# A hybrid decoder layer: a new order for the opening, with matmuls of ones between the first transposes

## The diff under test

The lists of the opening are reordered on all engines. TensorE gets 4, 3, 2 and 2 matmuls of ones (512 columns each) behind the four first transposes, and f0 to f3 stand ahead of v0; queries come sooner and gates last. The value projection waits for its second half of weights only at its fifth matmul. The fifth block of x is asked for once the second part of w_in has landed; three of the four parts of w_out are asked for once the tenth block of x has landed. The squares of the first four norms go to a buffer of their own; the constants are loaded and worked out behind the first norms; two loads of x for the residual go to the end of the opening's list.

```diff
--- before.py
+++ after.py
@@ -40,25 +40,26 @@
 WIN_AFTER = (1, 3, 3, 3, 3, 3, 3, 3, 2, 3, 3)
 IN_TILE = {"f": 0, "g": 2, "j": 4, "q": 6}
 CHUNKS_EARLY = 12
+WARM = (4, 3, 2, 2)
 
 
 
 FIRST = {
     "pe": """
-T-4 T-3 T-2 T-1 f0 f1 v0 v1 q0 q1 f2 T0 T1 v2 f3 v3 j0 j1 j2 ak q2 j3 g0 g1 T2 g2 T3 g3 av q3
+T-4 W0 T-3 W1 T-2 W2 T-1 W3 f0 f1 f2 f3 v0 v1 v2 v3 q0 q1 T0 q2 j0 q3 j1 T1 j2 ak j3 T2 av g0 T3 g1 g2 g3
 """,
     "act": """
-n-4 n-3 n-2 n-1 T-4 T-2 f0 f1 v0 v1 n0 n1 e0 e1 f2 v2 f3 v3 T0 e2 j0 j1 j2 T1 n2 ak n3 fx e3 j3 g0
-g1 T2 g2 T3 g3
+n-4 n-3 n-2 n-1 T-4 T-2 Y f0 f1 e0 f2 v0 e1 v1 v2 n0 f3 v3 e2 T0 n1 j0 e3 j1 T1 j2 n2 ak j3 T2 n3 fx
+g0 T3 g1 g2 g3
 """,
     "dve": """
-c-4 c-3 c-2 c-1 T-3 T-1 b0 b1 c0 c1 q0 q1 b2 b3 fx q2 c2 c3 q3 av
+c-4 c-3 c-2 c-1 T-3 T-1 Y b0 b1 b2 c0 q0 q1 b3 q2 c1 fx q3 c2 c3 av
 """,
     "pool": """
-L0 L1 L8 L9 L6 L7 L4 L5 L10 b0 b1 b2 L2 L3 b3 O0 O1 O2 O3
+L0 L1 L8 L9 L6 L7 L4 L5 L10 b0 b1 L2 L3 b2 b3 O0 O1 O2 O3
 """,
     "sp": """
-l-6 l-5 l-4 l-3 l-2 l-1 l0 k0 w4 l1 k1 w5 l2 k2 k3 l3
+l-6 l-5 l-4 l-3 l-2 l-1 k0 k1 l0 k2 l1 k3 l2 l3 w4 w5
 """,
 }
 
@@ -251,6 +252,10 @@
         return ("wout", n)
     if kind in ("Wg", "Wu"):
         return ("wb", kind[1], n)
+    if kind == "W":
+        return ("warm", n)
+    if kind == "Y":
+        return ("consts",)
     if kind == "P":
         return ("pre", 3 * t + n)
     return (NAMES[kind], t, n)
@@ -340,6 +345,8 @@
     kind, key = piece[0], piece[1:]
     if kind in DENSE:
         end = {"f": "zs", "g": "gsil", "j": "aq", "q": "qt", "v": "vt", "ak": "ak", "av": "av", "out": "hadd", "ot": "ote"}[kind]
+        if kind == "f" and key[0] == 0 and key[1] >= 2:
+            return [((BANK_H1, BANK_O)[key[1] - 2], (end,) + key)]
         if kind == "out" and key[0] == NST - 1:
             return [(BANK_A[key[2]], (end,) + key)]
         if kind == "out" and key[0] == NST - 2 and key[1] == 3:
@@ -412,13 +419,13 @@
     bank = {}
     bank_free = {}
     held = {}
-    dense = 0
+    dense = 2
     for piece in plan["pe"]:
         mine = banks_of(piece, dense)
         bank[piece] = [b for b, _ in mine]
         bank_free[piece] = [held.get(b) for b, _ in mine]
         held.update(mine)
-        if piece[0] in DENSE:
+        if piece[0] in DENSE and piece[:3] not in (("f", 0, 2), ("f", 0, 3)):
             dense += 1
     for piece in plan["pe"]:
         if piece[0] == "down" and piece[4] > 0:
@@ -540,6 +547,7 @@
         tmp4 = cns[:, 24:28]
         lnoml = cns[:, 28:32]
         nhalf = cns[:, 32:33]
+        squares = PT[:, 0, 0:2, :].rearrange("p a b -> p (a b)")
         hgw = cst[:, C_HGW:C_HGW + 1]
         bk = cst[:, C_BK:C_BK + 1]
         convw = cst[:, C_CW:C_CW + 66].rearrange("p (c j) -> p c j", j=3)
@@ -616,6 +624,9 @@
                     for c in range(KC):
                         ins = eng.transpose(out=pv[:, c, :], in_=ub[:, c * P:(c + 1) * P], identity=ident[:])
                     ins.then_inc(sems["utp"], 1)
+                elif kind == "warm":
+                    for i in range(WARM[key[0]]):
+                        mm(ps[1][:, 0:512], lhsT=ones[:], rhs=vaug[:].rearrange("p a b c -> p (a b c)")[:, 0:512], start=True, stop=True)
                 elif kind in ("f", "g", "j", "q"):
                     t, h = key
                     w = IN_TILE[kind] + h // 2
@@ -652,10 +663,9 @@
                 elif kind == "v":
                     t, s = key
                     line.wait_ge(*turned(0, t, s))
-                    line.wait_ge(s_wi[8], 16)
-                    line.wait_ge(s_wi[9], 16)
                     bank_wait(piece)
                     for kc in range(KC):
+                        line.wait_ge(s_wi[8 + kc // 4], 16)
                         wt = wi[8 + kc // 4][:].rearrange("p (a b) -> p a b", b=512)
                         ins = mm(ps[bank[piece][0]][:, 0:512], lhsT=uT[t % 2][:, kc, s * P:(s + 1) * P], rhs=wt[:, kc % 4, :], start=(kc == 0), stop=(kc == KC - 1))
                     ins.then_inc(sems["proj"], 1)
@@ -764,22 +774,25 @@
         def scalar_program(eng):
             line = Line(eng)
             act = eng.activation
-            line.wait_ge(setup["dve"], 1)
-            act(out=tmp4, in_=tmp4, func=AF.Exp).then_inc(setup["act"], 1)
-            line.wait_ge(setup["dve"], 4)
-            act(out=lnoml, in_=oml, func=AF.Ln)
-            line.wait_ge(setup["cst"], 16)
-            act(out=esink, in_=cst[:, C_SINK:C_SINK + 8], func=AF.Exp).then_inc(setup["act"], 1)
+            line.wait_ge(setup["pool"], 1)
+            act(out=stat[:, 63:64], in_=zero[:, 0:1], func=AF.Exp)
             for piece in plan["act"]:
                 kind, key = piece[0], piece[1:]
-                if kind in ("na", "final"):
+                if kind == "consts":
+                    line.wait_ge(setup["dve"], 1)
+                    act(out=tmp4, in_=tmp4, func=AF.Exp).then_inc(setup["act"], 1)
+                    line.wait_ge(setup["dve"], 4)
+                    act(out=lnoml, in_=oml, func=AF.Ln)
+                    line.wait_ge(setup["cst"], 16)
+                    act(out=esink, in_=cst[:, C_SINK:C_SINK + 8], func=AF.Exp).then_inc(setup["act"], 1)
+                elif kind in ("na", "final"):
                     i = turn[piece]
                     ssq, rstd = stat[:, 4 * (i % 16):4 * (i % 16) + 1], stat[:, 4 * (i % 16) + 1:4 * (i % 16) + 2]
-                    if slot_free(i):
+                    if i >= 4:
                         line.wait_ge(*slot_free(i))
                     if kind == "na":
                         line.wait_ge(*dma("xl", *key))
-                        act(out=ubf[i % 2][:], in_=norm_in(*key)[:], func=AF.Square, scale=D ** -0.5, accum_out=ssq).then_inc(sems["sqr"], 1)
+                        act(out=ubf[i % 2][:] if i >= 4 else squares, in_=norm_in(*key)[:], func=AF.Square, scale=D ** -0.5, accum_out=ssq).then_inc(sems["sqr"], 1)
                     else:
                         t, s = key
                         line.wait_ge(*ev("dadd", t, s, 1))
@@ -905,21 +918,24 @@
         def vector_program(eng):
             line = Line(eng)
             tt, stt = eng.tensor_tensor, eng.scalar_tensor_tensor
-            line.wait_ge(setup["cst"], 16)
-            tt(out=tmp4, in0=cst[:, C_LBL + 4:C_LBL + 8], in1=cst[:, C_LBL:C_LBL + 4], op=ALU.subtract).then_inc(setup["dve"], 1)
-            line.wait_ge(setup["act"], 1)
-            eng.tensor_scalar_add(out=lb, in0=tmp4, scalar1=1.0).then_inc(setup["dve"], 1)
-            line.wait_ge(setup["dve"], 2)
-            eng.reciprocal(out=lb, in_=lb).then_inc(setup["dve"], 1)
-            line.wait_ge(setup["dve"], 3)
-            tt(out=oml, in0=tmp4, in1=lb, op=ALU.mult).then_inc(setup["dve"], 1)
-            eng.tensor_scalar_mul(out=bq8, in0=cst[:, C_BQ:C_BQ + 4], scalar1=0.125).then_inc(setup["dve"], 1)
             line.wait_ge(setup["pool"], 8)
             for piece in plan["dve"]:
                 kind, key = piece[0], piece[1:]
-                if kind == "nc":
+                if kind == "consts":
+                    line.wait_ge(setup["cst"], 16)
+                    tt(out=tmp4, in0=cst[:, C_LBL + 4:C_LBL + 8], in1=cst[:, C_LBL:C_LBL + 4], op=ALU.subtract).then_inc(setup["dve"], 1)
+                    line.wait_ge(setup["act"], 1)
+                    eng.tensor_scalar_add(out=lb, in0=tmp4, scalar1=1.0).then_inc(setup["dve"], 1)
+                    line.wait_ge(setup["dve"], 2)
+                    eng.reciprocal(out=lb, in_=lb).then_inc(setup["dve"], 1)
+                    line.wait_ge(setup["dve"], 3)
+                    tt(out=oml, in0=tmp4, in1=lb, op=ALU.mult).then_inc(setup["dve"], 1)
+                    eng.tensor_scalar_mul(out=bq8, in0=cst[:, C_BQ:C_BQ + 4], scalar1=0.125).then_inc(setup["dve"], 1)
+                elif kind == "nc":
                     k, t, s = key
                     i = turn[("na",) + key]
+                    if 2 <= i < 4:
+                        line.wait_ge(*slot_free(i))
                     line.wait_ge(setup["nw%d" % k], 16)
                     line.wait_ge(*ev(root_signals(("na",) + key)[1], "na", *key))
                     stt(out=ubf[i % 2][:], in0=norm_in(*key)[:], scalar=stat[:, 4 * (i % 16) + 1:4 * (i % 16) + 2], in1=(nwb if k else nwa)[:], op0=ALU.mult, op1=ALU.mult).then_inc(sems["ubf"], 1)
@@ -1065,6 +1081,8 @@
                 elif kind == "wout":
                     i = key[0]
                     line.wait_ge(*dma("kt", 0, 3))
+                    if i > 0:
+                        line.wait_ge(*dma("xl", 0, 2, 1))
                     eng.dma_start(out=wo[i][:], in_=wout_d[:, i * 2048:(i + 1) * 2048].rearrange("p (a b) -> p a b", b=512)).then_inc(s_wo[i], 16)
                 elif kind == "pre":
                     m, i = CAST_EARLY[key[0]]
@@ -1152,7 +1170,6 @@
                 slot, _ = landed[piece]
                 ins.then_inc(d_sem[slot], 16)
 
-            eng.dma_start(out=cst[:], in_=cst_d).then_inc(setup["cst"], 16)
```

(4 more changed lines are left out.)

## The program it belongs to

```python
u = rmsnorm(h, norm_mix_w)
proj = u @ w_in                      # 1024 x 2816
hq, hf, hi, hg, att = split(proj)    # 512, 512, 512, 512, 768
f = lb + (1 - lb) * sigmoid(hf);  k = 1 - f;  q = hq * 128 ** -0.5
o_hg = rmsnorm(hgrn2_chunkwise(q, k, hi, log(f)), hg_norm_w) * silu(hg)
o_att = sliding_window_attention_with_sinks(aq, ak, av, sinks)   # att + b_attn, 8 heads, window 128
h = h + concat(o_hg, o_att) @ w_out
v = rmsnorm(h, norm_ffn_w)
gate = causal_depthwise_conv(v @ w_gate, conv_w, conv_b)         # 2816 wide
h = h + (silu(gate) * (v @ w_up)) @ w_down
out = rmsnorm(h, final_norm_w)
```

## The kernel as it stood

| | |
|---|---|
| median of 3 runs | 1448.69 us (1448.33 to 1448.77) |
| profiled execution | 1450.2 us, span of its slowest core 1448.7 us |
| spans of the 8 cores | 1446.1 to 1448.7 us |
| busy, share of the span | TensorE 98%, VectorE 56%, ScalarE 46%, GpSimd 42% |
| TensorE in 40 equal slices | 4 tenths in the first, 9 (90% or more) in all others |
| DMA share in the first five slices | 9 9 8 7 7 tenths |
| chain that ended last | TensorE 95%, DMA 3%, VectorE 1% |

### Profiler output for the unedited kernel

One profiled execution on the slowest core, in us unless ns is written; L12 is line 12 of the kernel. 1 busy time (PEld: TensorE's weight loads), 2 busy tenths in 40 slices (PEclk: granted clock), 3 DMA queues, 4 the chain that ended last, 5 costly groups with the idle time before them and its releaser, 6 DMA issues.

```text
span 1448.7 us, 25464 instructions; the slowest of 8 cores (1446.1 to 1448.7 us)
## 1 busy us (share of the span) xinstructions
PE 1419.0 (98%) x7858; PEld 669.7 (46%) x7858; DVE 806.4 (56%) x1230; ACT 664.0 (46%) x1204; POOL 609.4 (42%) x979
## 2 busy tenths in 40 slices
PE   4999999999999999999999999999999999999998
PEld 1545455455445544444444444444444444444443
DVE  3376655756557476536636635745744644654652
ACT  3887777777778675223323313313322323322322
POOL 3274554736546475424315414514423423422430
PEclk9999999999999999999999999999999999999999
DMA  9987778776866798660060051042033024023002
GB/s 188 195 154 185 140 172 159 163 169 140 190 149 154 151 193 219 191 186 15 1 177 27 1 160 45 1 127 73 4 99 91 15 60 130 15 59 102 30 1 87
DMA packets 127476, 160.11 MB, mean 111 GB/s; under 512 B 93808, under 2 KB 93936, under 8 KB 127344
## 3 DMA queue, kind: packets, MB, share of 16 engines
q1 hardware_dynamic: 117824, 124.40, 32.9%
q0 software_dynamic: 9520, 34.08, 13.3%
HBM read 128.05 MB, written 42.47 MB: 118 GB/s over the span
## 4 chain that ended last, share of the span: by engine, by line
PE 95%; DMA 3%; DVE 1%; issue 0%; POOL 0%; ACT 0%; SPq 0%; DVEq 0%; POOLq 0%; ACTq 0%
PE ps L750 42%; PE ps L760 20%; PE ps L629 15%; PE ps L739 8%; PE ps L660 4%; PE ps L711 1%; DMA wi<-w_in 1%; PE ps L721 1%; PE ps L650 1%; PE ps L639 1%; DMA xr<-x 1%; DMA uT<-ubf 1%; PE ps L681 1%; PE ps L700 0%; PE ps L693 0%
## 5 line engine op out<-in xcount | busy, mean ns | idle before, releaser
L750 PE MATMUL ps<-uT,wg 128*128 128x512 bf16 x1408 | 316.8, 379 | 1.0 <-DMA uT<-ubf 0.8
L750 PE MATMUL ps<-uT,wu 128*128 128x512 bf16 x1408 | 317.8, 379 | 0.0
L760 PE MATMUL ps<-wd,actT 128*128 128x512 bf16 x1408 | 306.5, 379 | 0.0
L629 PE MATMUL ps<-uT,wi 128*128 128x512 bf16 x1024 | 237.9, 382 | 0.9 <-DVE uT L929 0.9
L760 PEld LDWEIGHTS ps<-wd,actT 128*128 128x128 bf16 x1408 | 137.7, 98 | 166.2
L750 PEld LDWEIGHTS ps<-uT,wg 128*128 128x128 bf16 x1408 | 137.3, 98 | 166.1 <-issue 1.8
L750 PEld LDWEIGHTS ps<-uT,wu 128*128 128x128 bf16 x1408 | 137.3, 98 | 165.4 <-issue 0.7
L1145 POOL TENSOR_SCALAR R<-R,csts 128x512 f32<-128x512 f32 x176 | 161.4, 917 | 87.1 <-ACT R L902 86.5
L896 ACT ACTIVATE R<-ps 128x512 f32<-128x512 f32 x176 | 104.3, 593 | 199.2 <-DVE R L1014 141.4
L1024 DVE TENSOR_TENSOR actT<-ps,R 128x512 bf16<-128x512 f32 x176 | 120.2, 687 | 135.3 <-PE ps L750 101.2
L902 ACT ACTIVATE R<-R 128x512 f32<-128x512 f32 x176 | 109.1, 629 | 187.9 <-DVE R L1014 148.7
(11 more groups left out here) (123 smaller groups left out, 1531.1 us busy)
## 6 DMA issues: line engine op xcount, KB each, us to landing
xr<-x SPq DMA_DIRECT2D x34, 512.0 KB, 5.1
h_mid<-xr SPq DMA_DIRECT2D x32, 512.0 KB, 4.6
xa<-h_mid SPq DMA_DIRECT2D x32, 512.0 KB, 6.1
xr<-h_mid SPq DMA_DIRECT2D x32, 512.0 KB, 5.3
out<-xr SPq DMA_DIRECT2D x32, 512.0 KB, 2.8
xa<-x SPq DMA_DIRECT2D x30, 512.0 KB, 5.0
wi<-w_in POOLq DMA_DIRECT2D x11, 512.0 KB, 15.7
w_down_cast<-w_down POOLq DMA_DIRECT2D x10, 512.0 KB, 7.0
```

The lines of the kernel that those rows point to most:

```text
L629: ins = mm(ps[bank[piece][0]][:, 0:T], lhsT=wt[:, kc, m * P:(m + 1) * P], rhs=uT[t % 2][:, kc, :], start=(kc == 0), stop=(kc == KC - 1))
L750: ins = mm(ps[bank[piece][0]][:, 0:T], lhsT=wbt[w][:, kc, m * P:(m + 1) * P], rhs=vT[:, kc, :], start=(kc == 0), stop=(kc == KC - 1))
L760: ins = mm(ps[bank[piece][0]][:, 0:512], lhsT=actT[:, c, s * P:(s + 1) * P], rhs=wbt[w][:, c % 4, :], start=(c == 0), stop=(c == NFC - 1))
```

## A guess before measuring

TensorE was taken to bound the kernel, with DMA queues the limit in the opening. Gains of up to 7.5 us, less 1.5 us, gave 1448.7 - 6 = 1442.7 us, between 1439.5 and 1446.2.

## Timing with the edit

The edit hardly moved the run time (+0.35%).

The kernel got slower. In the executions in which every core kept its clock the changed kernel took 1453.70, 1454.15 and 1454.91 us, the kernel before 1448.77 us in the median of nine; the ratio is 1.0035, with a 95% interval of 1.0022 to 1.0048. In the other executions of the changed kernels some cores ran long stretches at a lower granted clock, so beside the ratios I compare single cores, the median of all with a mean granted clock over 0.99 (called undisturbed here, as is an execution of eight such cores).

The account below looks back on a forecast made before the run.

Parts of the forecast that it names:

- the head start: In the opening, TensorE gains from moved projections, fuller clock and an earlier f0: up to 7.5 us in sum.
- two and a half projections moved into idle time: Opening, TensorE's 4.21 us wait for value weights: f2 and f3 move in, 3.5 us, and half of v0, 0.9 us.
- 2.8 us of clock: Value projections v0 and v1: if the ones bring full clock, 6.22 us becomes 3.46, a gain of 2.8 us.
- half a microsecond of earlier start: f0 starts perhaps 0.5 us sooner: second-tile x stops competing with the first two weights, the last square skips a transpose wait.
- the last of three asked for together: Transfer of the value weights' second half that TensorE awaits: 15.66 us in the chain, about 5 us for each of three.
- The ones: Matmuls of ones between the opening's transposes keep TensorE active, perhaps giving v0 and v1 full clock, 2.8 us.
- I take off 1.5 us: Deduction for later weights perhaps late at q2, j0 and the gates, and for state updates on ScalarE, 91% busy 60-80 us.
- Everything after the opening is unchanged: Behind the opening the kernel stays TensorE-bound, so what is won should reach the end: 1448.7 - 6 = 1442.7 us.
- The slower side: GpSimd stops for x's tenth block before w_out, delaying its first state update; with late weights too, 1450 us; slower 0.04.

## Afterwards

### Why the prediction was wrong

I predicted 1442.7 us, 6 us faster; the kernel became 5.4 us slower than its 1448.8 us (1454.15 us in the median of the undisturbed executions), a ratio of 1.0035.

**The main cause.** A late load of x ate the head start, and then a stretch behind the opening took 3.3 us longer than before. The new order puts the DMA transposes of the first two keys ahead of the load of the seventh block of x in SyncE's list, and the third transpose of the second tile, which needs that block, ahead of the gates. The load took 16.4 us instead of 7.3; TensorE stood 5.4 us in front of the transpose, and its clock had fallen to the lower of its levels, 1.2 GHz, when it went on, which cost another 2.2 us (from the third transpose to the fourth 6.1 us, at full clock 4.0). That is 7.6 us, more than the whole head start of 7.2. With the loads of x put back among the key transposes as they stood before, and nothing else changed, that wait was gone, the load took 10.4 us, and the median core at full clock went from 1451.2 to 1447.9 us; 1446.2 is the kernel before. With two of the weights asked for about 16 us later and the order left, the load still took 15 to 18.5 us on seven of eight cores and 12.3 on one. So the order makes most of the delay. It does not make all of it: with the old order back the load took 9.6 to 10.9 us, in the kernel before 7.2 to 9.4.

**The head start: near in its sum, by two misses that offset each other.** The prediction counted 4.4 us for two and a half projections moved into idle time, 2.8 us of clock and half a microsecond of earlier start, up to 7.5 us in all. At 54 us the changed kernel is four projections, 4 x 1.73 = 6.9 us, and another 0.3 us ahead. The moved projections came as counted: when the second half of the value weights lands, two and a half more are done. But the weights landed at 29.9 us instead of 31.8, 1.9 us of earlier start where half a microsecond was counted: GpSimd asked for them from 13.4 us on instead of 14.9. And the clock gave 0.9 us and not 2.8 on this core: the rest of the value projections lost 1.7 us to the lower clock, where v0 and v1 had lost 2.6. On two other cores they ran at full clock. So the sum owes something to luck. The prediction also read the awaited weights as the last of three asked for together; they are the third of eight, which leaves the 5 us for each as it was.

**The ones: no effect.** The prediction gave them credit for full clock in the value projections. Without the ones the median core took 1451.1 us, with them 1451.2, and the value projections ran at full clock, 32 matmuls in 7.07 us. They speed up work that ends in a wait for the second half of the value weights in any case, and on one core the clock fell in that longer wait: 7.89 us for 28 matmuls that take 6.20 at full clock. The Trainium skill, in "TensorE: Matmul & The Clock Gate", Part 1, says that the default state is throttled and that activity releases the throttle; the traces agree: without the ones f0 to f3 take 9.93 us, with them 7.07. They also show the level lost again: it was 0.50 granted from 58 to 62 us, behind the wait of 5.4 us.

**"I take off 1.5 us" for late weights and for ScalarE: this is the step that failed.** Against the gain the prediction set only this. I named weights that might be late, at q2, j0 and the gates. These cost little in the changed kernel: 0.6 and 0.8 us at the attention queries on two cores, nothing on two others. I never asked which block of x the moved transposes need, when it is asked for and what stands ahead of it in its own queue. The diff has both orders in plain sight: k0 k1 l0 in place of l0 k0, and T2 in front of the gates. The loss was 7.6 us there, and none was counted.

**"Everything after the opening is unchanged": the second miss.** The 1.5 us also stood for state updates that might not follow a busy ScalarE; the loss behind the opening alone was twice that, 3.3 us (19.0 us on each undisturbed core, before 15.7). With the gates last, ScalarE still has two norms and a table load to do behind the last silu before it copies the first state: 5.0 us in both traces, before and after. Before, the attention values and one projection (3.5 us of TensorE's work) stood behind the last gate and hid this down to a wait of 0.3 us; now none does and TensorE waits 1.6, 1.2 and 0.4 us. With the attention values put behind the gates the first of these was gone and the stretch took 17.2 us, 1.8 less, but the end moved only 0.4, since the values were missing ahead of the fourth transpose, which waits for the next load of x. The other 1.5 us of this loss, among them the wait of 1.2 us for VectorE, no run took away; their cause stays open. The table load is 1.28 us; the Trainium skill, in "ScalarE: Activation LUTs", section "What ACT_TABLE_LOAD costs", gives about 1283 ns for it, and the trace agrees.

**The slower side, named but with the wrong cause.** I gave it 4 chances in 100 and put it on GpSimd's stop for the tenth block of x, 12.1 us in the trace. With that stop taken out the state update came at 63.8 us instead of 73.3, and the median core took 1452.3 us: no gain. GpSimd was idle there, and TensorE did not wait for it.

**The account.** One core after (1452.2 us) against one before (1448.7 us): 7.2 us ahead at 54 us, 7.6 lost at the third transpose, 3.3 lost in the stretch behind the opening, 3.7 us behind; the traces show 3.8 at 90 us and 3.5 at the end. Over all undisturbed cores of the two traced executions it comes to the same: the opening ends at 69.8 to 71.9 us after and at 69.4 to 71.5 before, so the late load took the head start and little more, and the kernel is slower by the 3.3 us behind it. The medians of these cores, 1451.3 and 1447.35 us, differ by 3.9; the medians over all runs by 5.0. Part of that is that the traced execution of before, at 1450.2 us, was 1.4 over its kernel's median; the rest I did not break down.

With neither loss mended alone nor both together did a kernel come under the kernel before: with the loads of x in their old order and the attention values behind the gates it took 1448.05 us in the median core, and with the loads in their old order alone 1447.9. The fourth transpose then waits for the eighth block of x, 3.9 to 5.8 us with both mended and up to 4.1 us with the loads alone, so the opening is bound by its transfers, and a head start won ahead of them does not last.

What stays open is whether the key transposes hold x by standing in the same queue or by slowing every transfer beside them; both fit, since no kernel here asked for them from another queue.

### What to carry to other kernels

When a change lets the bottleneck engine run ahead, list each thing it now needs earlier and look up when that transfer is asked for, what stands ahead of it in its queue, and how long it took with that company; here a head start of 7.2 us met a load that landed at 56.3 us instead of 49.1. Work that is only needed later (here the transposes of keys) goes behind the loads that the next step needs, even if its data is ready first. Matmuls that only warm the clock gained nothing here, where the work behind them ended in a wait for data. A bottleneck engine at work until the end of one stretch can still have lost cover for the next: look at what the last pieces of the old order were hiding.

### What the runs showed that I had not expected

- A DMA transpose of keys took 7.1 us to land when asked for at 42.7 us in the kernel before (7.0 to 9.2 on its eight cores), and 18.7 to 21.1 us when asked for at 28.5 to 30 us with keys ahead of x, with most of w_in in flight; even asked for at 38.1 us, behind x, it took 18.3 us. A plain load of 512 KB asked for behind it took 12.3 to 18.5 us instead of 7.3.
- From 58 to 60 us the DMA share is 0.00, right behind a stretch at 1.07: all that was in flight had landed at about the time of the late block, and what follows was only asked for when that block had been worked. The serial chain was block, norm, next block.
- Moving the attention values, 1.8 us of work, behind the gates removed a wait of 1.6 us and brought 0.4 us; with the other fix in place it brought nothing. In a stretch bound by transfers the same work can be cut out of one wait and reappear in the next.
